# Experts of a mixture layer in blocks of two column halves of 64 tokens, 64 blocks instead of 70

## The chip, the cores and the metric

The kernel runs on one core of a Trainium2 chip. The metric is the device time of one execution in microseconds (us), as the median of three runs. TensorE (PE in the rows, PEld for its weight loads) multiplies; VectorE (DVE), ScalarE (ACT) and GpSimd (POOL) do the rest of the arithmetic; SyncE (SP) issues most transfers, POOL the gathers, scatters and the experts' stores. All data are 32-bit floats, and one 32-bit matrix product is recorded as two passes of TensorE.

## The reference, cut to what matters

There are 640 tokens (128 of context, 512 latent) of width 1024. After the token mixers, each token is sent to 8 of 64 experts, and every token also goes through one shared expert:

```python
def swiglu(x, w_gate, w_up, w_down):
    return (jax.nn.silu(x @ w_gate) * (x @ w_up)) @ w_down

def moe_ffn(h, p):
    t = h.reshape(B * L, D)                                   # D = 1024
    scores = jax.nn.sigmoid((t @ p['w_router']).astype(jnp.float32))
    ...                                                       # best 4 of 8 groups, then best 8 experts
    w = w / jnp.sum(w, axis=-1, keepdims=True) * ROUTED_SCALE
    routed = routed_experts(t, idx, w, p['we_gate'], p['we_up'], p['we_down'])
    shared = swiglu(t, p['ws_gate'], p['ws_up'], p['ws_down'])
    return (routed + shared).reshape(B, L, D)
```

An expert has gate and up matrices of 1024 x 256 and a down matrix of 256 x 1024, 3 MB in all. How many of the 640 tokens an expert gets follows from the inputs: 80 on average, from 21 to 170 here. Counted in blocks of 128 tokens of one expert, the 64 experts make 70 blocks; counted in halves of 64 tokens they make 110 halves (64 first ones and 46 more).

## The kernel before

The stages run one after another: projection, the RWKV scan, the GLA scan with the merge of branches, `output_and_route`, `experts`, `combine`. Between stages all engines meet at a barrier.

`output_and_route` multiplies the merged branches with `w_out` (`mix`), norms, routes, and computes the shared expert for the five tiles of 128 tokens (`gate_up(t)`, `down(t)` on PE, `gate`, `down` on ACT, `silu(t)` on DVE). Meanwhile POOL scatters token numbers into a list per expert in DRAM (`scatter`, 40 scatters; each is waited for before the next). When all tiles are routed, a chain of DVE operations that starts with the copy of the counts `cnt` (L1903) makes a table with a row per block: `B_EXPERT`, `B_PART`, `B_ROW`, `B_SLOT`, and `U_BLOCK`, after which block an expert's weights are free. SP takes it through DRAM into `m.table`.

`experts` first fetches the list of each block (POOL, after the barrier), turns it on PE (L2098) and multiplies it out on DVE into gather indices. Then it goes through the blocks, two to a lap. For a block POOL gathers 128 token rows in four quarters (`gather`, L2054), DVE transposes them (`turn_x`), PE multiplies with gate and up (`block_of`, L2129: 8 products, 16 passes, 512 columns each), ACT and DVE make `hs`, PE transposes it (`turn_hs`, L2104) and multiplies with down (`down`, L2113: 4 products, 8 passes), ACT and DVE copy the result out, and POOL stores 128 rows of `y_dram` (`store`, L2067); stores follow one another, since the last rows of one block are overwritten by the next. On PE a block stands in this order: six products of gate and up, `turn_hs` of the block before, the last two products, `down` of the block before.

The weights lie in a ring of four slots. SP fills it in the order of the experts. For expert e it waits until gate and up of expert e-4 were used (`gu_mm`), issues gate and up (`load_gu`, L2002), waits for e-4's down products (`y_mm`), issues the two halves of down (`load_dn`, L2009), and only then reports to PE that the weights of expert e-1 have landed (`arrived`, L2012: `gu_ready`, `dn_ready`). PE waits for `gu_ready` before a block's first product.

`combine` gathers for each token its 8 rows of `y_dram`, adds them with the weights, and norms.

Of the kernel before, what the change touches and what calls it, by code (L numbers as in the profile page):

```python
# [15 lines left out]
ALU = mybir.AluOpType  # L16
# [3 lines left out]
P = 128  # L20
D = 1024
# [629 lines left out]
def rwkv_scan(nc, m, r):  # L651
# [12 lines left out]
    with Tools(nc, "rwkv_scan") as a:  # L664
# [9 lines left out]
        Snat, Sout, step = two("Snat", [P, 2, C]), two("Sout", [P, 2, C]), two("step", [P, 2, NQ])  # L674
        ps = [a.ps(f"ps_scan{d}", [P, 4, 512]) for d in range(2)]
# [19 lines left out]
        with nc.Block() as block:  # L695

            @block.sync
            def _(sp):
# [14 lines left out]
                sp.wait_ge(merge_in, 48)  # L713

            @block.gpsimd
# [852 lines left out]
N_EXP, N_GRP, TOP_K, TOP_G, FF = 64, 8, 8, 4, 256  # L1568
MAX_BLOCKS = N_EXP + T * TOP_K // P

TAB = 5
(B_EXPERT, B_PART, B_ROW, B_SLOT, U_BLOCK) = range(5)


def group(t):
    return 0 if t == CTX else 1


def output_and_route(nc, m):


    with Tools(nc, "output_and_route") as a:
        w_out = m.w_out_sb
        w_r = a.sb("w_router_sb", [P, KD, N_EXP])
        w_gu = a.sb("ws_gu", [P, KD, 2 * FF])
        w_dn = a.sb("ws_dn", [P, 2, D])
        mod = a.sb("mod_rows_b", [P, 2, 3, D])  # L1590
        sq = a.sb("sq_e", [P, D])
        h2, h2_quarters = a.sb("h2", [P, 2, D]), a.sb("h2_quarters", [P, 2, D])

        h2T = [m.merged[:, :, t * P:(t + 1) * P] for t in range(NT)]
        ss, rms = a.sb("ss_e", [P, NT]), a.sb("rms_e", [P, NT])
        sg, hs, hsT = a.sb("sg_e", [P, FF]), a.sb("hs_e", [P, 2, FF]), a.sb("hsT_e", [P, 2, FF])
        bias = a.sb("b_router_b", [P, N_EXP])
        rc = a.sb("route_c", [P, N_EXP + 1 + NT])
        score = a.sb("score", [P, NT, N_EXP])
        sel, selm, chosen = a.sb("sel", [P, N_EXP]), a.sb("selm", [P, N_EXP]), a.sb("chosen", [P, NT, N_EXP])  # L1600
        top, gs, g8, gm, pen = (a.sb(n, s) for n, s in (("top", [P, N_GRP, 8]), ("gs", [P, 8]), ("g8", [P, 8]),
                                                       ("gm", [P, 8]), ("pen", [P, 8])))
        idx_u, idx_g, eq_g = a.sb("idx_u", [P, 8], U32), a.sb("idx_g", [P, 8]), a.sb("eq_g", [P, TOP_G, N_GRP])
        e8, idx_e = a.sb("e8", [P, 8]), a.sb("idx_e", [P, NT, 8])
        eq = a.sb("eq_e", [P, NT, TOP_K, N_EXP])
        wide = a.sb("wide_e", [P, TOP_K, N_EXP])
        pos_in, pos8, addr = a.sb("pos_in", [P, N_EXP]), a.sb("pos8", [P, NT, 8]), a.sb("addr", [P, NT, 8])
        addr_u, tok_u = a.sb("addr_u", [P, NT, 8], U32), a.sb("tok_u", [P, NT], U32)
        zero_u = a.sb("zero_u", [P, N_EXP * T // P], U32)
        wsum = a.sb("wsum", [P, 1])  # L1610
        cnt, nb, end, base, tmp = (a.sb(n, [P, N_EXP]) for n in ("cnt", "nblk", "end", "basee", "tmpe"))
        col = a.sb("col_e", [P, TAB])
        pairs, last, offset = (a.sb(n, [P, 1]) for n in ("pairs_e", "last_e", "offset_e"))
        tab = a.sb("tab", [P, TAB], I32)
# [8 lines left out]
            "quarters_ok")))  # L1623
        iota_e, iota_p = rc[:, 0:N_EXP], rc[:, N_EXP:N_EXP + 1]
        ident, ones, before = (m.const[:, n * P:(n + 1) * P] for n in (IDENT, ONES, LT))
        row = lambda ap, n: ap.unsqueeze(1).to_broadcast([P, n, ap.shape[1]])
        with nc.Block() as block:
# [26 lines left out]
            def _(pool):  # L1654
# [28 lines left out]
                scatter(NT - 1)  # L1683

            @block.tensor
            def _(pe):
# [805 lines left out]
```

## Time and profile before

| | us |
|---|---|
| median of 3 runs (1940.29 to 1942.7) | 1941.78 |
| the profiled execution, its own time | 1943.24 |
| its span, first to last instruction | 1941.6 |
| PE busy (92% of the span) | 1794.7 |
| POOL busy (29%) | 558.3 |
| DVE busy (34%) | 660.9 |
| ACT busy (17%) | 325.7 |
| experts stage on PE, first product to the start of the last `down` | 1111.84 to 1850.37 |

The page gives for each engine its busy time, cuts the span into slices, and lists the groups of instructions by cost. A row of the timeline is a group of like instructions: its start, its length, engine and line, operation, count, and in brackets how long the engine had been idle before and what ended that. A row of the windows gives for one stretch the busy time of each engine, the granted share of TensorE's clock and the busy share of the transfer engines. A PE pass of 512 columns is recorded some 0.16 us longer than the distance to the next, since passes overlap at their ends; distances between starts are what counts.

### The profile page before, as it was taken

To read this page: it belongs to the slowest core of one execution; us is meant where nothing else is said; L and a number is where in the kernel's file an instruction comes from. 1 tells how busy PE (TensorE), PEld (TensorE's weight loads), DVE (VectorE), ACT (ScalarE), POOL (GpSimd) and SP (SyncE) were. 2 spreads that over 40 slices of the span, in tenths; PEclk is the share of its full clock that TensorE was granted. 3 is DMA by queue.
4 is the path that set the end of the run, shared out by engine and by line. 5 is a ranking of instruction groups with operands and counts; after the bars stand their busy time and mean duration, and the time that the engine had idled before them with its cause. 6 is when DMAs were issued, how large, how long until landed. Compare 5 with 4: busy or idle time off the path is not lost. (4 is left out here: it accounts for less than half of the span.)

```text
span 1941.6 us, 27225 instructions
## 1 busy us (share of the span) xinstructions
PE 1794.7 (92%) x9540; PEld 971.2 (50%) x9541; DVE 660.9 (34%) x1057; ACT 325.7 (17%) x599; POOL 558.3 (29%) x703
## 2 busy tenths in 40 slices
PE   6998998999889999999988499999999999999955
PEld 4544556998455655554454144444444444444422
DVE  4015503444876341000475122222222222222227
ACT  1003202322623110000120011111111111111101
POOL 0000002223112111111134344444444444444443
PEclk8998998999999999999988799999999999999979
DMA  9731103000101112513200599999889999899367
GB/s 380 280 136 43 47 18 145 7 4 4 56 28 41 41 43 67 196 55 113 86 11 12 213 396 394 402 393 402 340 319 405 398 394 346 321 403 401 137 252 289
DMA packets 110544, 389.17 MB, mean 200 GB/s; under 512 B 16487, under 2 KB 19143, under 8 KB 109946
## 3 DMA queue, kind: packets, MB, share of 16 engines
q1 hardware_dynamic: 79438, 292.29, 39.6%
q0 software_dynamic: 31024, 95.70, 12.9%
q8 instruction: 63, 1.03, 0.2%
q14 instruction: 19, 0.16, 0.0%
HBM read 342.95 MB, written 44.98 MB: 200 GB/s over the span
## 5 line engine op out<-in xcount | busy, mean ns | idle before, releaser
L2129 PE MATMUL ps_gu_b<-we_gu,merged 128*128 x1120 | 507.4, 596 | 13.3 <-DVE merged L2222 13.3
L2129 PEld LDWEIGHTS ps_gu_b<-we_gu,merged 128*128 128x128 f32 x1120 | 205.6, 191 | 253.8 <-issue 253.8
L2054 POOL DMA_INDIRECT merged<-h_dram,idx_b x288 | 277.5, 964 | 77.2 <-issue 67.1
L1257 PE MATMUL ps_merge<-hT_back,merge_ring 128*128 128x512 f32 (+1 forms) x1024 | 285.8, 435 | 14.1 <-ACT merge_gate L1348 11.0
L2113 PE MATMUL ps_y_b<-we_dn,proj 128*128 x560 | 251.8, 592 | 1.1 <-ACT proj L2163 1.1
L1257 PEld LDWEIGHTS ps_merge<-hT_back,merge_ring 128*128 128x128 f32 x1024 | 159.0, 191 | 140.8 <-issue 136.8
L2203 DVE TENSOR_TENSOR proj<-proj,ps_gu_b 128x256 f32<-128x256 f32 x70 | 29.5, 421 | 507.6 <-ACT proj L2154 507.6
L2113 PEld LDWEIGHTS ps_y_b<-we_dn,proj 128*128 128x128 f32 x560 | 106.3, 190 | 134.8 <-issue 134.8
L2067 POOL DMA_DIRECT2D y_dram<-proj x70 | 41.2, 588 | 323.1 <-ACT proj L2159 323.1
L617 PE MATMUL ps_in<-hT,w_tiles 128*128 128x128 f32 (+1 forms) x384 | 110.5, 449 | 6.2 <-PEq L110 6.2
L1225 POOL TENSOR_TENSOR merged<-merged,merge_part 128x640 f32<-128x640 f32 x23 | 37.7, 1640 | 227.1 <-DVE merge_part L1421 227.1
L329 PE MATMUL ps_turn_and_in<-hT,w_tiles 128*128 128x512 f32 (+1 forms) x320 | 91.7, 447 | 1.2 <-DVE hT L277 1.2
L617 PEld LDWEIGHTS ps_in<-hT,w_tiles 128*128 128x128 f32 x384 | 60.8, 198 | 56.1 <-issue 55.5
L1421 DVE TENSOR_TENSOR merge_part<-merge_gate,ps_merge 128x640 f32<-128x640 f32 x24 | 19.7, 821 | 197.6 <-ACT merge_gate L1348 197.6
L2197 DVE STREAM_TRANSPOSE merged<-merged 128x1024 f32<-128x1024 f32 x70 | 86.4, 1234 | 0.0
L2163 ACT ACTIVATE proj<-ps_gu_b 128x256 f32<-128x256 f32 x70 | 26.8, 383 | 325.5 <-PE ps_gu_b L2104 325.5
L1691 PE MATMUL ps_mix<-proj,merged 128*128 128x512 f32 x160 | 72.3, 611 | 8.3 <-DVE proj L1818 4.5
L2159 ACT ACTIVATE proj<-ps_y_b 128x512 f32<-128x512 f32 x70 | 41.8, 597 | 220.0 <-PE ps_y_b L2113 220.0
L1260 PE MATMUL ps_merge<-branch,merge_ring 128*128 128x512 f32 (+1 forms) x256 | 74.5, 434 | 0.0
L329 PEld LDWEIGHTS ps_turn_and_in<-hT,w_tiles 128*128 128x128 f32 x320 | 50.3, 196 | 47.9 <-issue 47.9
L2288 PE MATMUL ps_sum<-rows_g,diag_w 128*128 128x512 f32 x100 | 48.7, 635 | 25.2 <-DMA rows_g<-y_dram,y_row 24.8
L736 POOL TENSOR_TENSOR OFF<-kept,masks 128x256 f32<-128x256 f32 x50 | 35.7, 735 | 91.8 <-DVE kept L1014 52.1
(381 smaller groups left out, 1974.3 us busy)
## 6 DMA issues: line engine op xcount, KB each, us to landing
we_gu<-we_gate SPq DMA_DIRECT2D x64, 1024.0 KB, 10.4
we_gu<-we_up SPq DMA_DIRECT2D x64, 1024.0 KB, 12.2
we_dn<-we_down SPq DMA_DIRECT2D x128, 512.0 KB, 5.6
y_dram<-proj POOLq DMA_DIRECT2D x70, 512.0 KB, 6.9
wmod<-w_mod SPq DMA_DIRECT2D x6, 4096.0 KB, 21.5
merge_ring<-w_merge SPq DMA_DIRECT2D x32, 640.0 KB, 3.9
w_tiles<-w_mix SPq DMA_DIRECT2D x22, 512.0 KB, 3.4
merged<-h_dram,idx_b POOLq DMA_INDIRECT x288, 6.2
```

Of the source, the lines that this page charges most:

```text
L329: mm = pe.matmul(ps[:, b, lo:hi], w[:, n % RING, k * P:(k + 1) * P], hT[:, k, lo:hi], start=(k == 0), stop=(k == KD - 1))
L617: mm = pe.matmul(ps[:, b, lo:hi], w[:, n % MIX_RING, k * P:(k + 1) * P], hT[:, k, lo:hi], start=(k == 0), stop=(k == KD - 1))
L1257: mm = pe.matmul(logit(b)[:, lo:hi], w[:, f % 2, k * P:(k + 1) * P], hT[:, k, lo:hi], start=(k == 0), stop=(k == KD - 1))
L1260: mm = pe.matmul(drive(b)[:, lo:hi], w[:, f % 2, k * P:(k + 1) * P], m.branch[:, 2 * n + k - KD, lo:hi], start=(k == KD), stop=(k == KD + 1))
L1691: mm = pe.matmul(ps_mix[:, n * 512:(n + 1) * 512], m.merged[:, k, t * P:(t + 1) * P], w_out[:, k, n * 512:(n + 1) * 512], start=(k == 0), ...
L2054: pool.indirect_dma_start(xg[:, b, g * D // Q:(g + 1) * D // Q], None, quarters, bass.IndirectOffsetOnAxis(ap=idx[:, b, g:g + 1], axis=0)) ...
L2067: pool.dma_start(m.y_dram[bass.ds(at, P), :], y[:, b, :]).then_inc(y_store[b], 16)
L2113: mm = pe.matmul(ps_y[:, c * 512:(c + 1) * 512], hsT[:, b, k * P:(k + 1) * P], w_dn[:, bass.ds(slot, 1), k, c * 512:(c + 1) * 512].rearran ...
L2129: mm = pe.matmul(ps_gu[:, b, :].rearrange("p (c n) -> p c n", c=2), xT[:, b, k, :], w_gu[:, bass.ds(slot, 1), k // 4, :, k % 4, :].rearran ...
L2159: act.activation(y[:, b, 512:D], ps_y[:, 512:D], ACT.Copy).then_inc(y_half_ok[1][b], 1)
L2197: dve.transpose(xT[:, b].rearrange("p k (g j) -> p k g j", g=Q), xg[:, b, :].rearrange("p (g k i) -> p k g i", g=Q, k=KD)).then_inc(xT_ok[ ...
L2288: mm = pe.matmul(ps[:, t % 2, cut], diag[:, t % 2, j, :], rows[:, t % LAPS, j, cut], start=(j == 0), stop=(j == ON_PE - 1))
```

## The change

A block now consists of two halves of 64 tokens. The lower half of the result's partitions (and of the array's columns) can belong to another expert than the upper one: each product becomes two, with 64 columns of tokens and with separate weights. The upper half of block (visit) t holds the first 64 tokens of the t-th expert, whose weights lie in slot t mod 4. The lower half holds a further 64 tokens of an expert whose weights are still in the ring; such further halves queue up and are taken one in each visit. Experts are visited in falling order, 64 visits in all for these inputs (16 rounds of four). A second plan, in which an expert is visited more than once, is chosen on the chip if the queue would reach further than three visits.

The table has three columns: `B_EXPERT`, `B_SLOT` (of the lower half) and `B_FREE`, twice the number of visits after which a slot's weights are no longer needed: t+1, or later if a further half of that expert stands in the queue. SP waits for it before it refills the slot. In SP's loop `arrived` of the slot before now stands between `load_gu` and the wait for `load_dn`.

Further: the store needs no order any more (a block has its own 128 rows); the rest of `y_dram`, 5120 rows, is filled with zeros by one transfer in the RWKV scan stage; the 40 scatters are no longer waited for one by one; the list is fetched and cast at the end of `output_and_route`; of the shared expert `gate_up(3)`, `gate_up(4)` and `down(2)` to `down(4)` move to the start of the experts stage, where they use slot 3 and work buffers of their own; the chain of DVE operations that makes the table is longer (83 operations from the counts to the end of the stage, 44 of them up to `list_row`).

```diff
@@ rwkv
             def _(pool):
                 pool.memset(kept[:], 0.0).then_inc(zeroed, 1)
+                pool.memset(blank[:], 0.0).then_inc(blank_set, 1)
...
                 sp.dma_start(m.hT_back[:], m.hT_dram).then_inc(merge_in, 16)
+                sp.wait_ge(blank_set, 1)
+                rest = m.y_dram[N_EXP * P:, :].rearrange("(p r) (q c) -> p (r q) c", p=P, q=4)
+                sp.dma_start(rest, blank[:].unsqueeze(1).to_broadcast([P, rest.shape[1], D // 4])).then_inc(blanked, 16)
@@ output_and_route
                             tok_u[:, t:t + 1], None).then_inc(scattered, 16)
-                        pool.wait_ge(scattered, 16 * (t * TOP_K + j + 1))
...
                 down(0)
-                for t in range(1, NT):
-                    if t + 1 < NT:
-                        gate_up(t + 1)
-                    down(t)
+                gate_up(2)
+                down(1)
...
+                ch.link(dve.tensor_tensor_scan(queue[:, 1:], tmp[:], zeros[:], 0.0, ALU.add, ALU.max))
...
+                ch.link(dve.scalar_tensor_tensor(out=last[:], in0=at_b[:, 1:2], scalar=main[:], in1=next_p[:],
+                                                 op0=ALU.mult, op1=ALU.max))
+                ch.link(dve.tensor_scalar(col[:, B_FREE:B_FREE + 1], last[:], 2.0, None, ALU.mult))
@@ experts, SP
-                with sp.Fori(1, N_EXP // SLOTS) as i:
+                n = rounds(sp)
+                with sp.Fori(1, n) as i:
                     for s in range(SLOTS):
-                        used = entry(sp, SLOTS * i + s - (SLOTS - 1), U_BLOCK, 1, MAX_BLOCKS)
-                        sp.wait_ge(gu_mm, used)
-                        load_gu(s, SLOTS * i + s)
-                        sp.wait_ge(y_mm, 2 * used)
-                        load_dn(s, SLOTS * i + s)
+                        free = entry(sp, SLOTS * i + s - SLOTS, B_FREE, 2, 2 * MAX_BLOCKS)
+                        e = of_visit(SLOTS * i + s)
+                        sp.wait_ge(gu_mm, free)
+                        load_gu(s, e)
                         if s:
                             arrived(s - 1, i + 1)
                         else:
                             arrived(SLOTS - 1, i)
+                        sp.wait_ge(y_mm[1], free)
+                        load_dn(s, e)
@@ experts, PE
+                shared_gate_up(3)
+                shared_down(2)
+                shared_gate_up(4)
+                shared_down(3)
+                shared_down(4)
...
-                def block_of(b, i, before):
-                    slot, expert = of_block(2 * i + b)
+                def block_of(b, i, t, s, before):
+                    slots = (entry(pe, t, B_SLOT, 0, SLOTS - 1), s)
                     pe.wait_ge(xT_ok[b], i + 1)
-                    pe.wait_ge(gu_ready, expert + 1)
+                    pe.wait_ge(gu_ready, t + 1)
...
-                        mm = pe.matmul(ps_gu[:, b, :].rearrange("p (c n) -> p c n", c=2), xT[:, b, k, :],
-                                       w_gu[:, bass.ds(slot, 1), k // 4, :, k % 4, :].rearrange("p a c n -> p (a c) n"),
-                                       start=(k == 0), stop=(k == KD - 1))
+                        for h in range(2):
+                            mm = pe.matmul(ps_gu[h * HALF:(h + 1) * HALF, b, :].rearrange("p (c n) -> p c n", c=2),
+                                           xT[:, b, k, h * HALF:(h + 1) * HALF],
+                                           w_gu[:, bass.ds(slots[h], 1), k // 4, :, k % 4, :
+                                                ].rearrange("p a c n -> p (a c) n") if h == 0 else
+                                           w_gu[:, slots[h], k // 4, :, k % 4, :], start=(k == 0), stop=(k == KD - 1))
```

On SP, one refill inside the loop of the experts stage stands like this before (DMA rows are the issues; the register rows of line L2012 belong to `arrived`, `table` is the table, its load makes a register of an entry):

```order
L2002 DMA we_gu<-we_gate 128x2x1024
L2002 DMA we_gu<-we_up 128x2x1024
L2027 REGISTER_ALU
L2009 DMA we_dn<-we_down 128x1024
L2009 ISA
L2009 DMA we_dn<-we_down 128x1024
L2012 REGISTER_ALU
L1991 ISA
L1991 TENSOR_LOAD table
L1991 ISA x2
L2002 ISA
```

In the changed kernel the same place reads as follows (`slots` is the ring of weights, L2118 belongs to `arrived`):

```order
L2108 DMA slots<-we_gate 128x2x1024
L2108 DMA slots<-we_up 128x2x1024
L2118 REGISTER_ALU
L2115 DMA slots<-we_down 128x1024
L2115 ISA
L2115 DMA slots<-we_down 128x1024
L2097 ISA
L2097 TENSOR_LOAD table
L2097 ISA x3
L2097 TENSOR_LOAD table
L2097 ISA x2
L2108 ISA
```

`arrived` moved from behind the two issues of down to ahead of them, and there are two loads from the table instead of one ahead of the next gate.

On PE, the end of one block in the loop before (`ps_gu_b` takes gate and up, `ps_y_b` the down product):

```order
L2104 MATMUL ps_gu_b<-const,proj 128x128 x2
L2129 ISA
L2129 MATMUL ps_gu_b<-we_gu,merged 128x512
L2129 ISA
L2129 MATMUL ps_gu_b<-we_gu,merged 128x512
```

and in the changed kernel (the size is that of the result, 64 partitions of one half):

```order
L2238 MATMUL ps_gu_b<-const,proj 128x128 x2
L2266 ISA
L2266 MATMUL ps_gu_b<-slots,proj 64x512 x2
L2266 ISA
L2266 MATMUL ps_gu_b<-slots,proj 64x512 x2
```

Each product became a pair for the two halves; the transposition `turn_hs` between them still uses all 128 columns.

## Rows read from the trace of the kernel before

**Rows 1.** Windows: stretch, length, busy us by engine, clock, DMA share, GB/s.

```profile
380.00:470.00 90.00, 88.13 (x2662) 85.56 (x2664) 40.46 (x96) 24.30 (x80) 24.02 (x34) 1.00 0.03 6
...
1130.00:1170.00 40.00, 40.00 (x100) 17.78 (x99) 9.99 (x15) 5.07 (x11) 18.23 (x27) 1.00 1.02 393
```

**Rows 2.** Timeline of PE, one block: start, length, engine, line, operation, count.

```profile
1400.83 0.38 PE L2104 MATMUL ps_gu_b<-const,proj 128*128 128x128 f32 x2
...
1402.76 3.60 PE L2113 MATMUL ps_y_b<-we_dn,proj 128*128 x8
...
1411.38 0.38 PE L2104 MATMUL ps_gu_b<-const,proj 128*128 128x128 f32 x2
```

**Rows 3.** The page, transfers: target, queue, count, KB each, us to landing.

```profile
we_gu<-we_up SPq DMA_DIRECT2D x64, 1024.0 KB, 12.2
...
y_dram<-proj POOLq DMA_DIRECT2D x70, 512.0 KB, 6.9
```

**Rows 4.** Timeline of PE: full-width passes, then passes in column tiles of 32.

```profile
111.54 8.92 PE L329 MATMUL ps_turn_and_in<-hT,w_tiles 128*128 128x512 f32 x32
120.39 1.92 PE L301 MATMUL ps_mod<-wmod,c_act 128*32 128x512 f32 x16
```

**Rows 5.** Timeline of PE: full width, column halves of 64, full width.

```profile
674.63 0.60 PE L1286 MATMUL ps_merge<-proj,g_kdtok 128*128 128x256 f32 x2
675.16 0.44 PE L1292 MATMUL ps_merge<-g_qd,g_late 128*64 128x128 f32 x4
...
675.86 0.39 PE L1296 MATMUL ps_merge<-g_sc,proj 128*64 128x128 f32 x4
676.18 0.70 PE L1286 MATMUL ps_merge<-proj,g_kdtok 128*128 128x256 f32 x2
```

**Rows 6.** Timeline of SP, one refill of the ring.

```profile
1311.61 0.88 SPq L2009 DMA_DIRECT2D we_dn<-we_down  x2
1313.61 0.56 SPq L2002 DMA_DIRECT2D we_gu<-we_gate  x1
1314.27 0.96 SPq L2002 DMA_DIRECT2D we_gu<-we_up  x1
...
1382.77 0.54 SPq L2002 DMA_DIRECT2D we_gu<-we_up  x1
```

**Rows 7.** Loads from the table, SP's: ns shortest/median/longest, first and last.

```profile
L1991 SPq TENSOR_LOAD <-table x60: 263/273/475, 1121.9 to 1787.0; - x60
```

**Rows 8.** Timeline of PE: work after three lengths of idle time.

```profile
292.41 7.84 PE L386 MATMUL ps_ch<-ch_dft,proj 128*128 128x256 f32 x20 [3.52 <-DMA ch_dft<-dft_channel]
...
909.02 15.67 PE L1691 MATMUL ps_mix<-proj,merged 128*128 128x512 f32 x32 [3.79 <-PEq L110]
...
927.35 14.00 PE L1691 MATMUL ps_mix<-proj,merged 128*128 128x512 f32 x32 [2.65 <-DVE proj L1818]
```

**Rows 9.** Windows, a stretch in which PE worked without a break.

```profile
294.00:297.00 3.00, 3.00 (x9) 1.88 (x8) 2.85 (x5) 1.20 (x4) 0.00 (x0) 0.50 0.97 415
```

**Rows 10.** Timeline, end of `output_and_route`: table chain on DVE, shared expert on PE.

```profile
1039.97 0.22 DVE L1903 COPY cnt<-ps_r 128x64 f32<-128x64 f32 x1
...
1048.90 0.15 DVE L1946 CAST list_row<-last_e 128x1 uint32<-128x1 f32 x1
...
1058.03 7.03 PE L1714 MATMUL ps_gu<-ws_gu,merged 128*128 128x512 f32 x16
...
1069.34 7.03 PE L1714 MATMUL ps_gu<-ws_gu,merged 128*128 128x512 f32 x16
```

**Rows 11.** Timeline, the change of stages and both ends of the experts stage.

```profile
1085.95 1.02 ACT L1782 ACTIVATE branch<-ps_y 128x1024 f32<-128x1024 f32 x1 [3.79 <-PE ps_y L1736]
1088.13 0.55 SPq L2002 DMA_DIRECT2D we_gu<-we_gate  x1
...
1111.84 14.99 PE L2129 MATMUL ps_gu_b<-we_gu,merged 128*128 x28 [13.25 <-DVE merged L2222]
...
1850.37 3.69 PE L2113 MATMUL ps_y_b<-we_dn,proj 128*128 x8 [1.14 <-ACT proj L2163]
```

More of the change, by code:

```diff
@@ new lines, in output_and_route @@
+        cnt, x_main, x_other, v_other, ends, tmp, visits, of_expert, zeros, fours = (room.take([P, N_EXP]) for _ in range(10))
+        more, places5, queue = room.take([P, N_EXP, PARTS]), room.take([P, 5, N_EXP]), room.take([P, N_EXP + 1])
+        sixties = room.take([P, PARTS])
+        reach, other, main, twice, exp_b, part_b, i_a, part_a, lag, last, pairs, next_p = (room.take([P, 1]) for _ in range(12))
+        at_a, at_b, rows2 = room.take([P, 4]), room.take([P, 2]), room.take([P, 2])
+        part8, odd8, on_a, queue8, time8, wide8 = (room.take([P, NT * TOP_K]) for _ in range(6))
@@ L1801, in _ @@
                 down(0)
-                for t in range(1, NT):
-                    if t + 1 < NT:
-                        gate(t + 1)
-                    down(t)
+                gate(2)
+                down(1)
             @block.vector
@@ L1937, in _ @@
-                take(c(U_BLOCK), base[:], iota_p)
-                ch.link(dve.tensor_tensor_scan(end[:], ones[:, 0:N_EXP], cnt[:], 0.0, ALU.mult, ALU.add))
-                ch.link(dve.tensor_sub(base[:], end[:], cnt[:]))
-                take(c(B_ROW), base[:], c(B_EXPERT))
-                ch.link(dve.tensor_add(c(B_ROW), c(B_ROW), offset[:]))
+                reduce = lambda to, of, op=ALU.add: ch.link(dve.tensor_reduce(to, of, AX.X, op))
+                first, queued, done = places5[:, 3, :], places5[:, 2, :], places5[:, 4, :]
@@ new lines, in _ @@
+                ch.link(dve.tensor_sub(first, ends[:], visits[:]))
+                ch.link(dve.scalar_tensor_tensor(out=queued, in0=queue[:, 0:N_EXP], scalar=main[:], in1=first,
+                                                 op0=ALU.mult, op1=ALU.add))
+                ch.link(dve.tensor_add(done, queued, x_main[:]))
+                ch.link(dve.tensor_scalar(tmp[:], ends[:], iota_p, None, ALU.is_le))
+                reduce(exp_b[:], tmp[:])
+                ch.link(dve.tensor_scalar(exp_b[:], exp_b[:], float(N_EXP - 1), None, ALU.min))
@@ new lines, in _ @@
+                ch.link(dve.tensor_scalar(tmp[:], fours[:], last[:], None, ALU.is_lt))
+                reduce(pairs[:], tmp[:])
+                ch.link(dve.tensor_scalar(m.laps[:, 0:1], pairs[:], 2.0, None, ALU.mult))
+                ch.link(dve.tensor_scalar(m.laps[:, 1:2], pairs[:], 2.0, 1.0, ALU.mult, ALU.subtract))
+                ch.link(dve.tensor_copy(m.laps[:, 2:3], pairs[:]))
+                ch.link(dve.tensor_sub(tmp[:], queued, first))
+                ch.link(dve.scalar_tensor_tensor(out=of_expert[:], in0=tmp[:, N_EXP - 1::-1], scalar=256.0,
+                                                 in1=places5[:, 3, N_EXP - 1::-1], op0=ALU.mult, op1=ALU.add))
```

410 lines of the change are left out of this document (267 added, 143 removed).

## The prediction

> **What bounds the kernel now.** I read the windows of the experts stage first, since it is two fifths of the span. PE is busy for 40.00 of 40 us at the full clock (2.4 GHz), and the transfer engines are busy too, at 393 GB/s [rows 1]: two resources stand near their limit. Then the timeline of one block: from the transposition of one block to that of the next 10.55 us, and the same in stretches with fewer transfers, so PE sets the pace [rows 2]. 8 passes take 3.60 us with a tail of about 0.17, that is 0.429 us each; 24 passes and two short transpositions of 0.11 make 10.52. I use 10.53. The page has 70 stores [rows 3], so 70 blocks, 737 us. From the first product at 1111.84 to the end of the last `down` (1850.37 + 3.69 = 1854.06) it is 742.2; the rest is a start at half clock (28 passes in 14.99 where 12.0 are due, 3 us) and an end of 2.4 [rows 11]. Last I read SP's refills, because the change gives slots other times of release.
>
> **Blocks: 70 become 64.** That takes away 6 x 10.53 = 63.2 us, if a pair of halves costs what one full product costs. Column tiles do run side by side here: 32 full-width passes take 8.92 us, while 16 passes in four column tiles of 32 take 1.92, tail included, so 0.44 per four [rows 4]; in halves of 64 columns the same holds, a pair of 128-column passes each 0.11 [rows 5]. Loading the weights of 64 columns hides as that of 128 does now.
>
> **Changes of the tile shape.** `turn_hs` stays at 128 columns, so each block goes from halves to full width and back. In the rows, two full passes of 256 columns end (0.43 after 674.63) at 675.06, and the first half starts at 675.16: 0.10. The other way, 4 passes as two pairs of 0.11 end at 676.08 and the next starts at 676.18: 0.10 again [rows 5]. Two per block, 64 blocks: +12 us; block 10.72. The Trainium skill, TensorEngine Tiling (Array Packing), Key Properties, says that changing the mode drains the TensorE, against which this change does nothing; it gives no price, and the sum goes by the row.
>
> **The ring, where the gain goes.** What counts is when a slot is free. The reference's routing gives the tokens per expert; in the order of visits (63 to 0) I let the further halves queue, one taken per visit. Of 64 experts, 36 release their slot in their own visit, 14 one visit later, 14 two visits later: visits 3, 17 and 39 to 50, since from 39 on twelve experts in a row bring a further half each while two wait. The furthest reach is three visits, so the first plan holds and there are 64 visits.
>
> Take v = t + 4, whose slot visit t releases two visits late. SP may issue down(v) only when `down` of v-2 is done. On PE that is the last work ahead of the first product of v. But v is reported to PE only in `arrived`, which now stands behind down(v), behind two loads from the table, and behind gate and up of v+1. So PE stands still while SP does this. Its length from before: the issue of down starts at 1311.61, gate at 1313.61, up ends at 1315.23, together 3.62 with one load and one report in it [rows 6]. One more load and check is between 0.27, the load alone [rows 7], and 1.12, all that stands between down's end (1312.49) and gate; I take 0.6, since check and address are part of the 1.12. The report leaves the gap, -0.1. The signal comes at the end of the last pass, 0.16 behind the start of the next, and PE needs some 0.2 to start. Sum 4.5 us; 3.7 if up is issued in 0.54 as at 1382.77 [rows 6] and the load costs 0.27; 5.0 with 1.12. For gaps of one visit or none the report comes a block earlier, and nothing waits. Fourteen gaps: +63 us (52 to 70).
>
> Are the bytes there by then? Gate and up of v follow down of v-1, one refill earlier; up lands 12.2 us after its issue [rows 3], so some 15 after that `down`, and the report is asked for 10.7 + 4.5 = 15.2 after it: about even, and with fewer bytes asked per us in these stretches, sooner. I add nothing.
>
> **The clock after each gap.** PE stands 4.3 us or more. After 3.79 us of idle time 32 passes took 15.67, after 2.65 us they took 14.00 [rows 8]; after 3.52 us, with PE back at 292.41, the granted clock stood at half (1.2 GHz) from 294 to 297 with PE busy throughout [rows 8, 9]. So a gap of this length costs 1.7 us more, up to 3 where half clock lasts longer; nothing if the clock doesn't fall. I take 1.7, from the nearest gap: 14 x 1.7 = +24 us (0 to 42).
>
> **The change of stages.** Now: the last copy of the shared expert ends at 1086.97, SP starts at 1088.13, a barrier of 1.2; the list is fetched and turned, the first rows gathered, and PE starts at 1111.84 [rows 11]. After: the scatters no longer wait for one another, and PE leaves this stage 27.8 us earlier, by two pairs of `gate_up` and `down` of 11.31 and a last `down` of 5.2 (1069.34 + 11.31 to 1085.95) [rows 10, 11]. The end is then the table chain on DVE. From the counts at 1039.97 to 1048.90, 39 operations took 0.23 each [rows 10]; of the new 83, ten of 512 elements take about 0.7, ten of 256 to 640 about 0.5, the rest 0.23, together 28 us, to 1068. Barrier: 1069.3. PE then turns the list (it is already there), and does the 27.8 us of the shared expert, the first 3 us later because of half clock, and starts the experts at 1102, while gathers and the first three slots arrive behind it. 1111.8 - 1102 = 9.8 us earlier (5 to 14, by the length of the chain), and the 3 us of half clock at the first block are gone from there.
>
> **At nothing.** The fill of 21 MB sits on SP in the scan stage, where the transfer engines are busy at 0.03 [rows 1]; at 393 GB/s it takes 53 us, and the merge weights queued behind it are wanted only after the barrier that follows. At a third of that rate it would show, some 10 us. POOL's new memset hides behind the load of masks; unordered stores free POOL, which waits for ACT anyway; `combine` reads as many rows as before.
>
> **Sum**, on the profiled execution's own 1943.2: -63.2 (blocks) + 12 (shape) - 9.8 (start) - 3 (half clock) + 63 (ring) + 24 (clock) = 1966. The median of before lies 1.5 below that execution, so 1965.
>
> **Rivals.**
> *The ring does not stall* (SP runs ahead far enough, or I have the report wrong). Then 1943.2 - 64 = 1879, less 1.5: 1878, much faster. For it: SP waits long for `down` today and PE never for weights. Against: the order of the rows on SP. It decides from the point where a slot released two visits late is still reported before PE asks.
> *The ring stalls, but the clock hardly falls*, or only after a few: 1966 - 24 - 1.5 = 1941, and 1930 if the stalls are at 3.7 too. For it: 2.65 us left the clock alone. Against: both gaps of 3.5 and 3.8.
> *Transfers become the limit*: a visit moves 4.2 MB, at 393 GB/s 10.7 us [rows 1], just the new block. If a refill that is issued late can't be made up, each of 64 visits loses up to 0.3 us: 1984.
> *The halves overlap only in part.* Both column rows speak against it [rows 4, 5]; nothing in the trace has two different streams of expert weights. If a pair took a quarter longer, 0.54, the stage would take 64 x 24 x 0.11 = 169 us more: 2134. The Trainium skill, TensorE: Matmul & The Clock Gate, Measured speedup vs the span model, has such a figure, 2.38 for three column tiles; the trace has four in the time of one.
>
> **How the numbers follow.** Forecast 0.64, no stall 0.13, stall without clock loss 0.15, transfers 0.06, part overlap 0.02. The forecast's own bounds are 52 to 70 for the ring, 10 to 42 for the clock and 5 either way at the start; they will not all fall on one side, so 1941 to 1990. The range 1934 to 1990 leaves out no stall, the part overlap and a few ends. A measurement tells some 0.2% (3.9 us) from no change: faster 0.19 (no stall, a part of the third case), same 0.09, slower 0.72.
>
> **What would show it.** Fourteen idle gaps on PE ahead of gate and up, twelve of them in a row two thirds through the stage, put down to SP or the arrival of weights, each 4 to 5 us; windows there with a clock below 1.00; blocks of 10.7 us elsewhere; PE's first expert product near 1102; shared products of tiles 3 and 4 right ahead of it. The forecast is wrong if these gaps are missing or under 3 us, if halves take more than 0.43 a pair, or if PE waits for weights in other visits too.

## The result: 2.9% slower, and the profile after

The changed kernel takes 1999.35 us (median of 4 runs, 1996.95 to 2002.42) where the kernel before takes 1942.24; the ratio is 1.0287, 95% interval 1.0254 to 1.0319. The kernel before was timed again beside every run below (medians 1941.2 to 1945.0), and each run's ratio is to those times, with a 95% interval behind it. The profiled execution took 2002.42, with a span of 2000.6; before it was 1943.24 and 1941.6. Cut at PE's first product of `output_and_route`, its first expert product and the end of the last `down`, the 59.0 us between the spans lie here:

| stretch on PE | before | after | difference | predicted |
|---|---|---|---|---|
| up to `output_and_route` (the scan is in it) | 909.02 | 934.51 | +25.5 | 0 |
| `output_and_route` to the first expert product | 202.8 | 195.8 | -7.0 | -9.8 |
| experts stage | 742.2 | 785.8 | +43.6 | +33 |
| `combine` | 87.5 | 84.5 | -3.0 | 0 |

The cuts after, in PE's timeline (start, length, line, operation, count, idle time before), which answer to [rows 8] and [rows 11]:

```profile
934.51 5.99 PE L1748 MATMUL ps_mix<-proj,merged 128*128 128x512 f32 x10 [3.79 <-PEq L110]
...
1099.41 1.11 PE L2205 MATMUL ps_gu_b<-const,proj 128*128 128x128 f32 x4 [13.03 <-PEq L110]
1100.31 9.22 PE L2211 MATMUL ps_shared_gu<-slots,merged 128*128 128x512 f32 x16
...
1130.31 12.24 PE L2266 MATMUL ps_gu_b<-slots,proj 128*64 x56
...
1912.47 3.65 PE L2248 MATMUL ps_y_b<-slots,proj 128*64 x16 [0.81 <-ACT proj L2302]
```

**The experts stage.** PE's waits name one place (engine, tile, line, releaser, us in total, times, longest):

```profile
PE ps_gu_b L2266 <- SPq L2119: 63.7, 14, 4.7
```

Fourteen gaps, all put down to `arrived` (L2119), 63.7 us. They stand ahead of visits 7, 21 and 43 to 54, each four visits behind one of those that the prediction named. Twelve of them follow one another from 1606 to 1801. Two of these, in PE's timeline:

```profile
1654.39 1.94 PE L2266 MATMUL ps_gu_b<-slots,proj 128*64 x8
1656.16 3.60 PE L2248 MATMUL ps_y_b<-slots,proj 128*64 x16
1664.18 7.07 PE L2266 MATMUL ps_gu_b<-slots,proj 128*64 x24 [4.42 <-SPq L2119]
1671.18 0.44 PE L2238 MATMUL ps_gu_b<-const,proj 128*128 128x128 f32 x2
1671.54 1.94 PE L2266 MATMUL ps_gu_b<-slots,proj 128*64 x8
1673.31 3.60 PE L2248 MATMUL ps_y_b<-slots,proj 128*64 x16
1681.51 1.11 PE L2266 MATMUL ps_gu_b<-slots,proj 128*64 x2 [4.59 <-SPq L2119]
```

and what SP does in the second gap:

```profile
1676.98 0.87 SPq L2115 DMA_DIRECT2D slots<-we_down  x2
1679.73 0.57 SPq L2108 DMA_DIRECT2D slots<-we_gate  x1
1680.40 0.84 SPq L2108 DMA_DIRECT2D slots<-we_up  x1
```

PE ends its pass at 1676.9; SP issues down, reads the table, issues gate and up of the next visit until 1681.24, and reports; PE starts at 1681.51, 0.27 later, so at this point the report did not wait long for bytes. That is the chain the prediction put together from [rows 6, 7]. A block without a gap stands elsewhere in the same timeline:

```profile
1148.05 5.32 PE L2266 MATMUL ps_gu_b<-slots,proj 128*64 x24
1153.30 0.44 PE L2238 MATMUL ps_gu_b<-const,proj 128*128 128x128 f32 x2
1153.67 1.94 PE L2266 MATMUL ps_gu_b<-slots,proj 128*64 x8
1155.43 3.60 PE L2248 MATMUL ps_y_b<-slots,proj 128*64 x16
1158.87 5.32 PE L2266 MATMUL ps_gu_b<-slots,proj 128*64 x24
```

From 1148.05 to 1158.87 it takes 10.82 us, and so does every block without a gap (the end of the stage aside). The same 24 passes (12 pairs) that take 5.32 here take 7.07 behind the gap of 4.42. From the start of one `down` to the next, the 14 blocks with a gap exceed 10.82 by 92.2 us in all: 63.7 of idle time, 2.3 because the gap begins only behind the 0.16 by which the last pass is recorded longer, and 26.2 of slower passes. The window of the first three us behind the gap of 4.42 (columns as in [rows 1]) has PE busy nearly throughout and the granted clock at 0.58 of full:

```profile
1664.00:1667.00 3.00, 2.82 (x8) 0.96 (x10) 0.00 (x0) 0.00 (x0) 2.39 (x3) 0.58 0.97 360
```

**The scan stage.** Windows of 65 us in which the fill of 21 MB runs for most of the time (stretch, length, busy us of PE, PEld, DVE, ACT, POOL, clock, DMA share, GB/s), of the kernel before:

```profile
320.00:385.00 65.00, 59.86 (x1752) 58.03 (x1754) 25.52 (x58) 19.36 (x51) 17.95 (x27) 0.97 0.18 67
```

and of the changed kernel:

```profile
320.00:385.00 65.00, 48.41 (x1197) 46.54 (x1199) 16.30 (x37) 14.59 (x35) 13.17 (x19) 0.87 1.05 357
```

PE gets through 1197 passes instead of 1752, every other engine through less too, and the clock is lower. PE's largest waits from 315 to 400 in the changed kernel:

```profile
PE ps_scan L827 <- issue: 3.1, 1, 3.1
PE ps_scan L799 <- issue: 3.0, 2, 2.3
...
PE ps_scan L814 <- issue: 2.5, 1, 2.5
PE ps_scan L760 <- issue: 2.2, 1, 2.2
PE ps_scan L787 <- issue: 1.9, 1, 1.9
PE ps_scan L841 <- issue: 1.7, 1, 1.7
PE ps_scan L801 <- issue: 1.5, 1, 1.5
```

Together 15.9 us of "issue", that is time in which PE waited for nothing that the profile shows; before, there were 1.3. What it did not have was its code (PE's instructions, which are loaded in blocks of 16 KB while it runs). The transfers from 328 to 382, by queue (packets, MB, share), in the kernel before:

```profile
q8 instruction: 13, 0.21, 1.6%
```

and in the changed one:

```profile
q1 hardware_dynamic: 18916, 19.37, 105.3%
q8 instruction: 8, 0.13, 0.9%
```

In 54 us 13 loads of code (16 KB each) landed before, now 8, while the fill filled all 16 transfer engines. The smaller number alone does not tell cause from effect, since a PE that is slow for another reason would need less code. The times do. Two of PE's waits in the changed kernel:

```profile
342.70 0.62 PE L787 MATMUL ps_scan<-XX,OFF 64*64 64x64 f32 x13 [1.94 <-issue]
...
370.67 0.27 PE L760 MATMUL ps_scan<-ar,bt 64*64 64x128 f32 x1 [2.23 <-issue]
```

By the trace's records of single packets, the loads of code ahead of them landed at 341.33 and 369.30, 1.4 us before PE went on. So it is with all eight waits for issue over 0.4 us from 315 to 400: each ends 1.3 to 1.5 us after a load of code landed. Once begun, a load took no longer than before (0.88 to 1.04 us; before 0.88 to 1.40); so the delay lies ahead of that. Taken product by product, PE is 2.2 us ahead of the kernel before at the first product of the scan, 22.1 behind at the 1500th, at 395, when the fill is over, and 21.6 behind at the end of the stage: the loss falls into the time of the fill.

### The profile page after: what moved, and what is told of

It reads as the page before. It is cut to its first block and busy times, and to the rows that moved or that the text cites. A ratio compares the mean times of both kernels' runs of the same rounds, so it can differ in the third digit from the quotient of the medians.

```text
span 2000.6 us, 28991 instructions
## 1 busy us (share of the span) xinstructions
PE 1788.0 (89%) x10920; PEld 884.4 (44%) x10921; DVE 659.7 (33%) x1069; ACT 317.9 (16%) x581; POOL 530.6 (27%) x662
## 5 line engine op out<-in xcount | busy, mean ns | idle before, releaser
L2266 PE MATMUL ps_gu_b<-slots,proj 128*64 (+1 forms) x2048 | 490.2, 623 | 63.7 <-SPq L2119 63.7
L2266 PEld LDWEIGHTS ps_gu_b<-slots,proj 128*64 128x64 f32 x2048 | 146.8, 143 | 354.0 <-issue 354.0
L2166 POOL DMA_INDIRECT proj<-h_dram,idx_b x264 | 254.1, 962 | 70.8 <-issue 61.4
L2248 PE MATMUL ps_y_b<-slots,proj 128*64 (+1 forms) x1024 | 230.6, 592 | 0.8 <-ACT proj L2302 0.8
L2248 PEld LDWEIGHTS ps_y_b<-slots,proj 128*64 128x64 f32 x1024 | 73.5, 137 | 146.6 <-issue 146.6
L2350 DVE STREAM_TRANSPOSE proj<-proj 128x1024 f32<-128x1024 f32 x64 | 79.0, 1235 | 0.0
```

The lines of the kernel that those rows point to most:

```text
L2166: pool.indirect_dma_start(xg[:, b, g * D // Q:(g + 1) * D // Q], None, quarters, bass.IndirectOffsetOnAxis(ap=idx[:, b, g:g + 1], axis=0)) ...
L2248: mm = pe.matmul(ps_y[h * HALF:(h + 1) * HALF, c * 512:(c + 1) * 512], hsT[:, b, k * P + h * HALF:k * P + (h + 1) * HALF], w_dn[:, bass.ds ...
L2266: mm = pe.matmul(ps_gu[h * HALF:(h + 1) * HALF, b, :].rearrange("p (c n) -> p c n", c=2), xT[:, b, k, h * HALF:(h + 1) * HALF], w_gu[:, ba ...
L2350: dve.transpose(xT[:, b].rearrange("p k (g j) -> p k g j", g=Q), xg[:, b, :].rearrange("p (g k i) -> p k g i", g=Q, k=KD)).then_inc(xT_ok[ ...
```

## Experiments

The theory that the runs test: the time after is that before, less 6 blocks, plus the ring's stalls with their clock, plus the fill's effect on the scan, plus a dearer change of tile shape. Rivals stand with each run. Where a run changes nothing in a part, its times there are those of the changed kernel.

**Without the fill.**

```diff
-                sp.wait_ge(blank_set, 1)
-                rest = m.y_dram[N_EXP * P:, :].rearrange("(p r) (q c) -> p (r q) c", p=P, q=4)
-                sp.dma_start(rest, blank[:].unsqueeze(1).to_broadcast([P, rest.shape[1], D // 4])).then_inc(blanked, 16)
...
-                sp.wait_ge(blanked, 16)
...
-                    pool.indirect_dma_start(rows[:, t % LAPS, j, :], None, m.y_dram,
+                    pool.indirect_dma_start(rows[:, t % LAPS, j, :], None, m.y_dram[0:N_EXP * P, :],
...
```

The second edit, in `combine`, keeps the gathers to the rows that the 64 visits write. POOL's memset stays.

> The changed kernel without the fill of 21 MB (combine's gathers then look only at the rows that the 64 visits write). In the changed kernel the scan stage ends 25.5 us later than before, and its transfer engines are busy throughout from 320 to 385. Theory: the fill holds up the loading of PE's own code in this stage, which is one long stretch of instructions: with the fill PE's waits put down to issue add up to some 16 us there, and in 328 to 382 only 8 loads of code land where 13 did before. Without the fill: output_and_route's first product back at about 909, these waits gone, all else as it was, PE's 64 us of waiting in the experts stage too: 1974. Rival: the scan is longer for another reason (POOL's new memset, the merge weights, another place of its buffers): 1990 to 2000.

Measured: 1973.69, ratio to before 1.0146 (1.0119 to 1.0174), so 25.7 us less than with the fill. PE's timeline and the code loads from 328 to 382:

```profile
910.18 15.46 PE L1744 MATMUL ps_mix<-proj,merged 128*128 128x512 f32 x32 [3.79 <-PEq L110]
```

```profile
q8 instruction: 13, 0.21, 1.7%
```

`output_and_route` starts 1.2 us later than before (909.02) instead of 25.5, and the code comes as before. The gaps in the experts stage are untouched (64.3 us, 14). The theory holds.

**The fill alone, in the kernel before.** The lines taken out above were put into the kernel before, at the same place (the fill goes to rows that are written later).

> The kernel before, with nothing of the change but the fill of 21 MB (and POOL's memset of the blank tile) at the same place of the scan stage. Theory (the fill alone makes the scan stage's 25.5 us): output_and_route's first product at 930 to 935 instead of 909.02, all behind it as before: 1962 to 1968. Rival (it takes the change's other code and buffers too): 1942 to 1955.

Measured: 1968.82, ratio 1.0137 (1.0110 to 1.0164), at the upper end of what was expected. PE starts `output_and_route` 24.0 us later:

```profile
933.05 12.23 PE L1697 MATMUL ps_mix<-proj,merged 128*128 128x512 f32 x24 [3.79 <-PEq L110]
```

Here too each wait for issue over 0.4 us in the fill's time ends 1.2 to 1.6 us after a load of code landed. The fill does it by itself; nothing else of the change is needed.

**The fill read from DRAM.** Is it the reading of SBUF beside the working engines?

```diff
-                sp.dma_start(rest, blank[:].unsqueeze(1).to_broadcast([P, rest.shape[1], D // 4])).then_inc(blanked, 16)
+                some = m.w_merge.rearrange("n p (q c) -> (n p q) c", c=D // 4).rearrange("(p r) c -> p r c", p=P)
+                sp.dma_start(rest, some).then_inc(blanked, 16)
```

> The changed kernel with the fill's 21 MB read from DRAM (the merge weights, as any bytes do: these rows are never used) in place of the blank tile in SBUF; same rows, same packets, same place. Theory (the fill delays loads of code, wherever it reads): loads of code in the scan stage again some 7 us apart while it runs, PE's waits for issue as before, the scan 20 us or more later than without the fill: 1995 to 2005, more if reading and writing DRAM takes longer than 66 us. Rival (what slows the scan is that the fill reads SBUF while DVE, ACT and POOL work there): PE is no slower than without the fill, 1974 to 1980.

Measured: 2006.35, ratio 1.0333 (1.0303 to 1.0362). Code loads from 328 to 382, and PE's first product behind the stage:

```profile
q8 instruction: 6, 0.10, 0.7%
```

```profile
941.63 3.79 PE L1749 MATMUL ps_mix<-proj,merged 128*128 128x512 f32 x5 [3.79 <-PEq L110]
```

No SBUF is read, and `output_and_route` starts 32.6 us later than before, more than with the fill from SBUF. The rival falls. The packets were not the same, as the expectation had it: the trace has 272 packets for 17.8 MB here, 64 KB each, so this run does not tell whether the longer packets or the reading of DRAM made the loss larger.

**Longer packets.**

```diff
-        blank, blank_set, blanked = a.sb("blank", [P, D // 4]), a.sem("blank_set"), a.sem("blanked")
+        blank, blank_set, blanked = a.sb("blank", [P, D // 2]), a.sem("blank_set"), a.sem("blanked")
...
-                sp.dma_start(rest, blank[:].unsqueeze(1).to_broadcast([P, rest.shape[1], D // 4])).then_inc(blanked, 16)
+                sp.dma_start(rest, blank[:].unsqueeze(1).to_broadcast([P, rest.shape[1], D // 2])).then_inc(blanked, 16)
```

> The changed kernel with the fill written in packets of 2 KB instead of 1 KB, same bytes, same place. In the changed kernel loads of code come 6.5 to 7 us apart during the fill, 4 us apart without, and PE's scan is 25.5 us later. Theory 1 (a load of code waits behind a certain number of packets of the fill): with longer packets each load waits longer, 9 us apart, and though the fill is over sooner, in some 53 us, the scan loses 28 to 32: 2002 to 2006. Theory 2 (the load gets a share of the time, whatever the packets): 7 us apart for 53 us, the scan loses 20 to 22: 1994 to 1996.

Measured: 1999.57, ratio 1.0291 (1.0265 to 1.0318). From 328 to 382:

```profile
q1 hardware_dynamic: 10175, 21.14, 103.5%
q8 instruction: 8, 0.13, 0.9%
```

With half as many packets still 8 loads, so from 1 to 2 KB a load does not wait behind a number of packets; theory 1 falls. `output_and_route` starts at 930.84, 21.8 us late, as theory 2 had it, but the gain of 3.7 over the changed kernel does not show in the medians, and the time is outside the 1994 to 1996 of theory 2.

**The fill in the merge stage.**

```diff
                 for f in range(2, NF):
                     tile(f)
...
+                    if f < 22:
+                        sp.dma_start(rest[:, (f - 2) * piece:(f - 1) * piece], blank[:].unsqueeze(1).to_broadcast(
+                            [P, piece, D // 4])).then_inc(blanked, 16)
```

> The fill of 21 MB is moved out of the scan stage into the merge stage behind it, in 20 pieces of 1 MB, one behind each load of merge weights. Theory (the fill hurts only where PE runs through new code fast, the scan stage's small products; the merge stage runs 128x512 products, and its transfers are at a quarter of their time): as without the fill, 1974. Rival (the fill delays code or the merge weights there too): PE waits for merge_ring or issue in the merge stage, 1980 to 1999.

Measured: 1973.74, ratio 1.0158 (1.0132 to 1.0183). As without the fill: there the same 21 MB cost nothing that can be measured. In the merge stage code is needed far less often: from 480 to 700 seven loads came in 220 us, with the fill and without it. The transfer engines were not full either, at 0.34 of their time (0.12 without the fill). The run changes the place and cuts the fill into pieces at once; which of the two would have been enough is not shown.

**SP's report first.**

```diff
                         sp.wait_ge(gu_mm, free)
                         load_gu(s, e)
                         if s:
-                            arrived(s - 1, i + 1)
+                            dn_arrived(s - 1, i + 1)
                         else:
-                            arrived(SLOTS - 1, i)
+                            dn_arrived(SLOTS - 1, i)
                         sp.wait_ge(y_mm[1], free)
                         load_dn(s, e)
+                        gu_arrived(s, i + 1)
```

(`gu_arrived` and `dn_arrived` are the two halves of `arrived`.)

> Only SP's order is changed: gate and up of a visit are reported to PE right behind the issue of its down, ahead of the loads from the table and of gate and up of the next visit. Theory (PE waits for SP's work between, the bytes have long landed): the 14 gaps shrink from 4.55 us to about 1.3 (0.87 for the issue of down, the rest signals), the clock doesn't fall after them, and each saves 3.25 plus about 1.75: 1929 to 1932. Rival (then the bytes are late): gate and up are still issued some 4 us after the release, and land 9 to 12 us later; asked for 12 us after it, they hold PE up for 1.5 to 4 us, the clock falls in some of the gaps: 1950 to 1985, and the waits are put down to the arrival of the weights.

Measured: 2005.09, ratio 1.0308 (1.0279 to 1.0336): no gain, and outside what either theory gave. PE's waits:

```profile
PE ps_gu_b L2271 <- SPq L2119: 73.9, 53, 3.6
```

The 14 long gaps became 53 short ones. SP now stands in the report until the bytes are there, in nearly every visit (48 waits for `up`, 322.6 us, from 1200 to 1890), and issues gate and up of the next visit only afterwards; up lands 10.4 us after its issue (median from 1620 to 1830), and the loss goes round. The rival had the mechanism, for the late visits only; that it would reach all visits neither theory said. The clock is nearly full (0.99 from 1130 to 1900, against 0.96).

**SP in the order of release.**

```diff
-                        sp.wait_ge(gu_mm, free)
-                        load_gu(s, e)
...
-                        sp.wait_ge(y_mm[1], free)
-                        load_dn(s, e)
+                        sp.wait_ge(gu_mm, gu_free)
+                        load_gu(s, e)
+                        gu_arrived(old, laps)
...
+                            sp.wait_ge(y_mm[1], dn_free)
+                            load_dn(old, e_dn)
+                            dn_arrived((s - 2) % SLOTS, i + 1 if s > 1 else i)
```

With gate and up of visit v, `old`, `dn_free` and `e_dn` are those of visit v-1; the report of down is that of v-2.

> SP issues in the order in which PE releases: gate and up of visit v+1, then the report of gate and up of v, then down of v. Nothing else is changed. Theory (the stall is made by SP's order alone): gate and up go out 3.6 us earlier than down and are asked for some 13 us after; gaps of 0 to 1 us, no fall of the clock: 1999 - 64 - 24 = 1911, up to 1920. Rival (two slots tied up for two visits leave too little time for 4.2 MB per visit): in visits 39 to 50 PE still waits 1 to 3 us each, for the weights now: 1925 to 1960.

Measured: 1907.69, ratio 0.9818 (0.9790 to 0.9846), 91.7 us less than the changed kernel. There is no wait for weights left in the experts stage, which takes 693.6 us instead of 785.8. SP's timeline there:

```profile
1606.62 0.56 SPq L2108 DMA_DIRECT2D slots<-we_gate  x1
1607.28 0.55 SPq L2108 DMA_DIRECT2D slots<-we_up  x1
1610.05 0.87 SPq L2115 DMA_DIRECT2D slots<-we_down  x2
1617.44 0.56 SPq L2108 DMA_DIRECT2D slots<-we_gate  x1
```

and PE's:

```profile
1609.66 5.32 PE L2281 MATMUL ps_gu_b<-slots,proj 128*64 x24
...
1620.48 5.32 PE L2281 MATMUL ps_gu_b<-slots,proj 128*64 x24
```

Gate and up of the block that starts at 1620.48 went out at 1606.62, behind the last gate and up product that needed the slot; down followed at 1610.05. The table is that of the changed kernel, so the late releases are all still there, twelve in a row. So the order on SP made the stall, not the ring's depth.

**No late release.**

```diff
-                ch.link(dve.tensor_scalar(col[:, B_FREE:B_FREE + 1], last[:], 2.0, None, ALU.mult))
+                ch.link(dve.tensor_scalar(col[:, B_FREE:B_FREE + 1], next_p[:], 2.0, None, ALU.mult))
...
-                ch.link(dve.tensor_add(col[:, B_SLOT:B_SLOT + 1], lag[:], last[:]))
+                ch.link(dve.tensor_copy(col[:, B_SLOT:B_SLOT + 1], mod4))
```

> SP's order is that of the changed kernel, but no slot is released late: in the table the first half of every block uses the slot of its own visit, and every slot is free after its own visit (the first halves then multiply by another expert's weights). Theory (SP's order stalls PE only for visits whose slot comes free two visits late): no gap in the experts stage, the clock full, blocks of 10.82: as with SP's order changed, 1905 to 1912. Rival (SP's order stalls PE whenever transfers are busy, the late release only makes it worse): gaps remain, above 1925.

("The first half" of a block is here the lower half, whose slot `B_SLOT` gives; it holds the further tokens.) This kernel leaves out the right weights for these tokens, so it gives another result than the layer; only its time is of use.

Measured: 1910.47, ratio 0.9830 (0.9804 to 0.9857). No gap either, blocks of 10.82. With SP's order as it was, the stall needs the late release; take away either and it is gone.

**The transposition in halves.**

```diff
                     for k in range(2):
-                        mm = pe.transpose(ps_gu[:, b, k * P:(k + 1) * P], hs[:, b, k * P:(k + 1) * P], ident)
+                        for h in range(2):
+                            at = k * P + h * HALF
+                            mm = pe.matmul(ps_gu[h * HALF:(h + 1) * HALF, b, k * P:(k + 1) * P],
+                                           hs[:, b, at:at + HALF], ident, start=True, stop=True)
...
```

(ACT and DVE then wait for two signals of each transposition instead of one.)

> The transposition of hs between the products is done in two column halves of 64 too, so PE never leaves halves in the experts stage. Theory (0.10 us for each change of shape, two per block): blocks of 10.82 become 10.62, 64 times 0.2 is 13: 1986. Rival 1 (the blocks' extra time is in the pairs, not in the change): 1999. Rival 2 (transfers are the limit at 10.8, since they are at 0.99 of their time from 1400 to 1600): PE's blocks are shorter but it waits for weights in other visits, 1992 to 1999.

Measured: 1993.08, ratio 1.0255 (1.0230 to 1.0280), 6.3 less than the changed kernel. PE's timeline:

```profile
1513.22 5.33 PE L2270 MATMUL ps_gu_b<-slots,proj 128*64 x24
1518.37 0.61 PE L2240 MATMUL ps_gu_b<-const,proj 128*64 128x128 f32 x8
1518.81 1.89 PE L2270 MATMUL ps_gu_b<-slots,proj 128*64 x8
1520.52 3.61 PE L2252 MATMUL ps_y_b<-slots,proj 128*64 x16
1523.96 2.32 PE L2270 MATMUL ps_gu_b<-slots,proj 128*64 x10
```

Blocks of 10.74, not 10.62, and not the rivals either: the time lies within what rival 2 gave, but PE waits for weights in the same 14 places alone (64.5 us). From `gate` and `up` to the transposition it is 5.15 (24 passes as 12 pairs of 0.429) where it was 5.25, from the transposition to the last products 0.44 where it was 0.37, from these to `down` 1.71 where it was 1.76. In halves the transposition is a product with the identity; it has eight records instead of two and takes 0.44 instead of the 0.22 of two short transpositions. So the change of shape had cost 0.30 a block (10.82 less 24 times 0.429 and 0.22); without it the dearer transposition takes 0.22 more, which leaves 0.08.

**All three.** SP's order of release, the fill in the merge stage, the transposition in halves.

> SP's loads in the order of release, the fill in the merge stage, and the transposition of hs in halves, together. Theory (the three are independent): 1999.4 - 91.7 (order) - 25.7 (fill) - 6.3 (transposition) = 1875.7, 3.4% below the kernel before. Rival (at a block of 10.73 the transfers are the limit): PE waits for gate and up in many visits, blocks back at 10.8 or more, 1882 to 1895.

Measured: 1880.12, ratio 0.9679 (0.9656 to 0.9702): 3.2% faster than the kernel before, the best of all, 4.4 us above what was expected. The window of its experts stage:

```profile
1130.00:1780.00 650.00, 650.00 (x3390) 235.05 (x3388) 163.67 (x244) 83.07 (x183) 291.17 (x422) 1.00 0.99 385
```

PE never waits in 650 us, at the full clock, with the transfer engines at 0.99 of their time. All blocks take 10.74, so the rival falls. On the profiled executions the parts account for it: of 2000.6 less 1878.3, 122.3 us between the spans, 97.5 lie in the experts stage (92.2 of gaps and clock, and 64 x 0.08 of blocks, make 97.3), 24.7 ahead of `output_and_route` and 1.0 in `combine`, less 0.8 in `output_and_route`. The expectation added differences of medians, and runs of one kernel lie up to 5.5 us apart (1996.95 to 2002.42). One such difference is seen: in the trace of SP's order of release it is 190.9 us from the first product of `output_and_route` to the first expert product (935.77 to 1126.66), where it is 195.8 in the changed kernel and 196.6 here, at a granted clock of 0.89 against 0.87 in both. How far each part makes up the 4.4 us is not shown.

## Why the prediction was wrong

The direction was right, the size not: +59.2 us on the profiled executions, where 22.8 were forecast and the range ended at 1990. Step by step:

- **Blocks, -63.2: right.** A pair of halves with two experts' weights costs what one full product costs: the blocks of the transposition in halves are 24 times 0.429 plus 0.44. The trace answers [rows 4, 5]; the rival of a part overlap is gone. The Trainium skill, TensorE: Matmul & The Clock Gate, Measured speedup vs the span model, has 2.38 for three column tiles; two tiles of 64 columns gave 2.0 here. One reading on the way was loose: the 32 passes of [rows 4] are half of 512 and half of 128 columns, so what the 0.44 per four is to be held against is the 0.429 of [rows 2].
- **Change of shape, +12: mis-sized.** It is +19, 64 times 0.30, 0.15 each way. The step took the 0.10 between starts from [rows 5] and left out that the first product behind a change takes longer: in the changed kernel the transposition is recorded at 0.44 where it is 0.38 in [rows 2], and the four pairs behind it at 1.94 where they are 1.89 with the transposition in halves. [rows 5] had it already, 0.44 against 0.39 and 0.70 against 0.60 for like products. The Trainium skill, TensorEngine Tiling (Array Packing), Key Properties, says that the change drains TensorE; the trace agrees, with 0.30 us a block.
- **Ring, +63 (52 to 70): right**, 63.7 us of idle time in 14 gaps of 4.4 to 4.7, 66.0 with the 0.16 of the last pass that the step counted in, and for the reason given: two runs that undo either half of it (release, order) lose it altogether. The 0.2 that PE needs to start came from no row; from the end of SP's last issue to PE's start it was 0.27 in the gap shown.
- **Clock, +24: nearly right**, 26.2. Eleven of the fourteen blocks lose 1.5 to 1.8, three 2.2 to 3.1.
- **Change of stages, -9.8: nearly right**, -7.0, in part by luck. From the copy of the counts (1068.01) to the first expert product it is 62.3 us, where the step had 62.0. But the terms given for the table chain add up to 26.5, not 28, and the chain took 29.3; PE came back 31.4 after the counts (1099.41) instead of 29.3, and what it did then took 30.9 instead of 32.7. The other 2.5 lie ahead of the counts; no run tells why. The 3 us of half clock at the first block are gone as said (12.24 for the first 28 pairs).
- **At nothing: the step that failed.** The fill of 21 MB in the scan stage was put at nothing; the stretch up to `output_and_route` lost 25.5 us, two thirds of what the sum lacked, and the fill alone, in the kernel before, costs 24.0. Without the fill the changed kernel takes 1973.69, 9 above the forecast. That the transfer engines are busy at 0.03 was right for the window of [rows 1], 380 to 470 (0.18 where the fill ran, from 320 to 385), and the 53 us at 393 GB/s were about right: it ran at 357 GB/s. The step asked only who waits for bytes queued behind the fill on SP. It did not ask who else uses the transfer engines: PE's own code comes through them, 16 KB every 4 us in a stage of short products, and with the engines full it comes every 7. The price was unknown, and the row for it was there: the page's queue of instructions. The step's sentence "it would show, some 10 us" was for another mechanism and stood in no bound of the range.
- **`combine`, 0: it is -3.0.** POOL's first gather comes 5.9 us after its last store instead of 8.3; no run tells why.

By stages, the 36.4 that were missing are 25.5 up to `output_and_route`, 2.8 at the change of stages and 10.8 in the experts stage, less 3.0 in `combine`; what remains is rounding and the difference between span and time. The 10.8 are 7 for the shape, 3 for the ring and 2 for the clock, less 1 to 2 in the blocks and at the end of the stage.

Of the rivals, "no ring stall" and "stall without clock loss" did not happen. "Transfers become the limit" did not either: with SP's loads in the order of release, 4.2 MB per visit arrive in time at 10.82 and at 10.74 us a block. No rival was about the fill; the range missed the time because of a term that no rival put a price on.

## What to carry to other kernels

That the stage around it moves no data does not make a large transfer free: look at what else goes through the transfer engines, code above all. Here it cost nothing in pieces in a stage where PE stays long on few instructions. In a ring whose slots come free at different times, issue each load in the order in which its slot is released. A report that waits for bytes holds up every load behind it on the same queue: put ahead of the next visit's loads it gained nothing (2005.09), put behind them, with the loads in the order of release, it gained 91.7 us. And count the stalls from the order of instructions on the issuing queue: that sum was right to 5%.

## What the runs showed of the hardware that was not expected

- With all 16 transfer engines at work on one transfer, loads of code came 7 us apart instead of 4, whether the transfer had 1 or 2 KB packets (8 and 8 loads in 54 us, against 13), and 9 us apart where it read DRAM in packets of 64 KB (6 loads). From 315 to 400 PE stood 15.9 us for it, and from 320 to 385 its clock was 0.87 of full in the mean, against 0.97. The Trainium skill, Runtime: NRT & Kernel Launch, Instruction fetch mechanics, says that the next 16 KB are fetched while the present ones run, and that this is mostly hidden. The trace agrees where transfers are few (1.3 us of waiting before), and not here. A load took no longer once it had begun; where it waits until then is open.
- One round trip between halves and full width cost 0.30 us, 0.15 each way: some 0.10 between starts and 0.05 in the first product behind.
- Each of the fourteen gaps was followed by the half clock (1.2 GHz). Of the shorter ones, with SP's report first, one of 2.10 us was not, one of 1.94 and one of 3.60 were (24 passes in 5.37, 7.07 and 7.05; granted clock behind the gap 1.00, 0.50 and 0.50):

```profile
1278.93 5.37 PE L2271 MATMUL ps_gu_b<-slots,proj 128*64 x24 [2.10 <-SPq L2119]
...
1656.82 7.05 PE L2271 MATMUL ps_gu_b<-slots,proj 128*64 x24 [3.60 <-SPq L2119]
...
1751.81 7.07 PE L2271 MATMUL ps_gu_b<-slots,proj 128*64 x24 [1.94 <-SPq L2119]
```

  So the length of the gap alone does not tell whether the clock falls.
